# Encoder block with 32 experts: expert 0 as an ordinary loop, down biases at expert 16, ranks ahead of half of the bias turning

## What was changed

On TensorE, expert 0 becomes a loop like every other, read from the table before its first pass; the picks stay in it. Each pass now begins its spread with the outcome of the pass before, so GpSimd clears `GT` and `yrows` for the first one. The down biases are added ahead of the loop of expert 16. Four dummy matmuls (`keep_busy`) are gone, and the ranks and counts come between the turning of the gate biases and that of the up biases. The picks use another PSUM bank, on VectorE's side too.

```diff
             norms(4, 8, 6, D)
+            pool.wait_ge(oproj_done, 8)
+            pool.memset(GT, 0.0).then_inc(GT_ready, 1)
+            pool.memset(yrows, 0.0).then_inc(yrows_ready, 1)
             norms(5, 9, 8, D, 1)
...
-            for j, (b, landed) in enumerate(((bg, bg_in), (bu, bu_in))):
+
+            def turn_biases(j, b, landed):
+
                 pe.wait_ge(landed, 16)
                 for m in range(FC):
                     at = (j * FC + m) * E
                     last = pe.transpose(banks[3][:, at:at + E], rows_of(b, m), ident[0:E, 0:E])
-            last.then_inc(biases_done, 1)
-            keep_busy(4, TURNED_BANK)
+                return last
+
+            turn_biases(0, bg, bg_in)
             pe.wait_ge(r_step, R_SEL)
             pe.matmul(banks[1][:, 0:E], tri, sel[:, 0, :], start=True, stop=True)
...
+            turn_biases(1, bu, bu_in).then_inc(biases_done, 1)
             pe.wait_ge(xs_done, TC)
...
-                pe.wait_ge(GT_ready, n)
-                pe.wait_ge(yrows_ready, n)
+                pe.wait_ge(GT_ready, n + 1)
+                pe.wait_ge(yrows_ready, n + 1)
...
-                pe.wait_ge(residual_done, TC)
...
-            def one_pass(p, first, e):
+            def one_pass(p, e):
                 pe.wait_ge(xT_ready, p + 1)
-                gates_and_ups(e, first)
+                gates_and_ups(e, e == 0)
                 gather(p + 2)
-                if not first:
-                    pe.wait_ge(gu_biased, p)
                 turn_gu(p)
-                if first:
-                    down_biases()
-                else:
-                    spread(p)
+                spread(p)
                 turn_gates(p)
                 turn_x(p + 2)
                 pe.wait_ge(act_ready, p + 1)
-                pe.wait_ge(GT_ready, p + 1)
+                pe.wait_ge(GT_ready, p + 2)
                 downs(e)
 
             turn_x(1)
             turn_routes()
-            one_pass(0, True, 0)
+            pe.wait_ge(residual_done, TC)
             pe.wait_ge(tab_ready, 1)
-            end = passes_upto(0)
-            with pe.If(end > 1):
-                with pe.Fori(1, end) as p:
-                    one_pass(p, False, 0)
-            for e in range(1, E):
+            end = 0
+            for e in range(E):
+                if e == E // 2:
+                    down_biases()
                 start, end = end, passes_upto(e)
                 with pe.Fori(start, end) as p:
-                    one_pass(p, False, e)
+                    one_pass(p, e)
             spread(end, last=True)
```

More of the change, by code:

```diff
@@ L663, in _ @@
             last.then_inc(gains_turned, 1)
-            def keep_busy(n, bank=X_BANK):
-                for _ in range(n):
-                    pe.matmul(banks[bank][:, SEQ:SEQ + P], ident, ident, start=True, stop=True)
             def turn_rows(src, bank_of, chunks=range(KC)):
@@ L887, in picks @@
                 pe.wait_ge(r_step, R_PICK)
-                pe.matmul(banks[3][:, 128:128 + TABLE], ones[0:E, :], ohz[:, :], start=True, stop=True)
+                pe.matmul(banks[TURNED_BANK][:, 128:128 + TABLE], ones[0:E, :], ohz[:, :], start=True, stop=True)
                 for c in range(TC):
@@ L891, in picks @@
                         at = 192 + (2 * j + c) * TABLE
-                        last = pe.matmul(banks[3][:, at:at + TABLE], rT[:, j, c * P:(c + 1) * P], oh[:, :],
+                        last = pe.matmul(banks[TURNED_BANK][:, at:at + TABLE], rT[:, j, c * P:(c + 1) * P], oh[:, :],
                                          start=True, stop=True)
@@ L1255, in _ @@
             dve.wait_ge(p64_ready, 1)
-            step(dve.scalar_tensor_tensor(out=base[:, :], in0=banks[3][:, 128:128 + TABLE], scalar=float(SLOTS),
+            step(dve.scalar_tensor_tensor(out=base[:, :], in0=banks[TURNED_BANK][:, 128:128 + TABLE], scalar=float(SLOTS),
                                           in1=p64[:, :], op0=ALU.mult, op1=ALU.subtract))
-            pick = banks[3][:, 192:192 + 4 * TABLE].rearrange("p (j c q) -> p j c q", j=2, c=TC)
+            pick = banks[TURNED_BANK][:, 192:192 + 4 * TABLE].rearrange("p (j c q) -> p j c q", j=2, c=TC)
             step(dve.tensor_tensor(slot_p[:, :, :], pick[:, 0], base[:, :].unsqueeze(1).broadcast_to([P, TC, TABLE]),
```

## The program it belongs to

```python
x = x + mix @ w_out[l]
hf = rms_norm(x, ffn_norm[l]).reshape(B * S, D)
y = moe_ffn(hf, ...)          # top 4 of 32 experts
x = x + y
return rms_norm(x, final_norm)

# within moe_ffn
logits = (h @ w_router + b_router).astype(jnp.float32)
top_vals, top_idx = lax.top_k(logits, TOP_K)
gates = jax.nn.softmax(top_vals, axis=-1)
...
    g = xb @ w_gate[e] + b_gate[e]
    u = xb @ w_up[e] + b_up[e]
    g = jnp.minimum(g, SWIGLU_LIMIT)
    u = jnp.clip(u, -SWIGLU_LIMIT, SWIGLU_LIMIT)
    act = (u + 1.0) * (g * jax.nn.sigmoid(SWIGLU_ALPHA * g))
    return (act @ w_down[e] + b_down[e]) * wts[:, None]
```

## The kernel as it stood

| what | value |
|---|---|
| median of 3 runs | 1085.94 us (1082.31 to 1089.69) |
| the profiled execution's own time | 1088.11 us |
| its span in the profile | 1085.5 us |
| TensorE matmul busy | 907.1 us (84%) |
| VectorE busy | 229.6 us (21%) |
| ScalarE busy | 164.7 us (15%) |
| GpSimd busy | 14.3 us (1%) |
| mean granted TensorE clock | 0.932 |
| HBM read | 419.35 MB |
| mean DMA rate over the span | 387 GB/s |

### Profiler output for the unedited kernel

One profiled execution on the slowest core, in us unless ns is written; L12 is line 12 of the kernel. 1 busy time (PEld: TensorE's weight loads), 2 busy tenths in 40 slices (PEclk: granted clock), 3 DMA queues, 4 the chain that ended last, 5 costly groups with the idle time before them and its releaser, 6 DMA issues.

```text
span 1085.5 us, 17082 instructions
## 1 busy us (share of the span) xinstructions
PE 907.1 (84%) x6751; PEld 356.5 (33%) x6751; DVE 229.6 (21%) x670; ACT 164.7 (15%) x370; POOL 14.3 (1%) x36
## 2 busy tenths in 40 slices
PE   7999998999996996676679999998778666656997
PEld 4555453333332331221123333333223221211332
DVE  3245431222221121111112221222112110101222
ACT  1224331111110110000001111111111000000111
POOL 1200000000000000000000000000000000000000
PEclk9999988999999998878889999999999887878999
DMA  9964279979999999999999999999999999999995
GB/s 322 408 278 155 88 270 413 420 299 421 421 421 422 421 421 421 420 423 420 421 421 421 421 420 422 420 420 421 421 421 421 421 420 422 421 422 421 421 421 235
DMA packets 64383, 421.20 MB, mean 388 GB/s; under 512 B 8012, under 2 KB 9192, under 8 KB 15176
## 3 DMA queue, kind: packets, MB, share of 16 engines
q1 hardware_dynamic: 62656, 419.80, 93.9%
q10 hardware_dynamic: 1672, 0.62, 0.2%
HBM read 419.35 MB, written 1.05 MB: 387 GB/s over the span
## 4 chain that ended last, share of the span: by engine, by line
PE 41%; DMA 33%; SPq 18%; DVE 5%; issue 2%; ACT 1%; DVEq 0%; ACTq 0%; POOL 0%
DMA ring<-w_up 22%; SPq L392 17%; PE bank L921 16%; PE bank L937 8%; DMA ring<-w_down 5%; PE bank L702 4%; DMA acc<-w_up 3%; DMA wout_a<-w_up 3%; PE bank L867 2%; PE sums L702 2%; DVE wout_a L1282 1%; PE bank L775 1%; PE bank L950 1%; PE sums L775 1%; DVE wout_a L1291 1%
## 5 line engine op out<-in xcount | busy, mean ns | idle before, releaser
L921 PE MATMUL bank<-ring,wout_a 128*32 128x512 f32 x2792 | 397.9, 664 | 135.9 <-DMA ring<-w_up 108.2
L921 PEld LDWEIGHTS bank<-ring,wout_a 128*32 128x32 f32 x2792 | 116.3, 117 | 402.7 <-issue 401.3
L937 PE MATMUL bank<-ring,wout_a 128*32 128x512 f32 x1424 | 167.7, 600 | 21.1 <-DVE wout_a L1294 14.2
L1282 DVE TENSOR_TENSOR wout_a<-bank,qT_a 128x512 f32<-128x512 f32 x48 | 33.2, 692 | 703.8 <-PE bank L950 703.8
L634 ACT ACTIVATE wout_a<-bank 128x512 f32<-128x512 f32 x48 | 28.7, 597 | 503.0 <-PE bank L921 503.0
L967 PE MATMUL sums<-wout_a 64*128 64x512 f32 x384 | 95.4, 615 | 0.8 <-ACT wout_a L641 0.8
L937 PEld LDWEIGHTS bank<-ring,wout_a 128*32 128x32 f32 x1424 | 48.2, 110 | 106.9 <-issue 62.6
L641 ACT ACTIVATE wout_a<-bank 128x512 f32<-128x512 f32 x48 | 28.7, 598 | 192.9 <-PE bank L937 192.9
L867 PE MATMUL bank<-xs,wout_a 128*32 128x256 f32 x784 | 55.5, 396 | 0.6 <-DVE wout_a L1216 0.6
L921 PE MATMUL bank<-acc,wout_a 128*32 128x512 f32 x168 | 44.5, 655 | 0.0
L867 PEld LDWEIGHTS bank<-xs,wout_a 128*32 128x32 f32 x784 | 31.7, 117 | 38.5 <-issue 32.9
(11 more groups left out here) (191 smaller groups left out, 517.6 us busy)
## 6 DMA issues: line engine op xcount, KB each, us to landing
ring<-w_gate SPq DMA_DIRECT2D x128, 1024.0 KB, 26.1
ring<-w_down SPq DMA_DIRECT2D x117, 1024.0 KB, 26.0
ring<-w_up SPq DMA_DIRECT2D x105, 1024.0 KB, 26.7
acc<-w_up SPq DMA_DIRECT2D x12, 1024.0 KB, 26.3
wout_a<-w_up SPq DMA_DIRECT2D x11, 1024.0 KB, 27.5
ring<-w_in SPq DMA_DIRECT2D x9, 1024.0 KB, 15.4
wout_a<-w_down SPq DMA_DIRECT2D x6, 1024.0 KB, 25.1
acc<-w_down SPq DMA_DIRECT2D x5, 1024.0 KB, 26.6
```

Of the source, the lines that this page charges most:

```text
L921: last = pe.matmul(banks[ROWS_BANK][q * SLOTS:(q + 1) * SLOTS, :], x_k, unit(e, 2 * j + side)[:, at:at + 512], start=(k == 0), stop=(k == ...
L937: last = pe.matmul(banks[Y_BANK][q * SLOTS:(q + 1) * SLOTS, :], act_t[:, act_at(k):act_at(k) + SLOTS], unit(e, u)[:, at:at + 512], start=( ...
L1282: dve.tensor_tensor(gu.rearrange("p (b s) -> p b s", s=SLOTS), banks[TURNED_BANK][:, :].rearrange("p (b s) -> p b s", s=SLOTS), bias_e[:, ...
```

## A guess before measuring

The prediction took TensorE's chain up to expert 2's last pass, behind the weight stream's 7.1 us stop, to set the end. Its terms summed to -5.7 us, about -6 with some clock regained: 1080 us, range 1075.5 to 1085.5 us.

## On the chip

Run time stayed within half a per cent, down by 0.23%.

| what | before | after |
|---|---|---|
| median of 20 runs, us | 1085.09 (1082.31 to 1089.85) | 1083.28 (1081.23 to 1085.65) |
| ratio of after to before, 95% interval | | 0.9977 [0.9967, 0.9988] |
| profiled execution, us; its span | 1088.11; 1085.5 | 1082.82; 1080.9 |
| mean granted TensorE clock | 0.932 | 0.929 |

The change gained 1.8 us by the medians, and 2.5 us (1.3 to 3.6) by the ratio and its interval.

The account below looks back on a forecast made before the run.

Parts of the forecast that it names:

- Whatever shortens TensorE's chain moves the end by as much, up to 7 us: TensorE's chain up to expert 2's last pass: shortening it moves stream and end forward equally, up to about 7 us.
- Gap of 4.0 us gone: Between pass 0 and the first looped pass: TensorE's 4.00 us wait goes, as no branch is skipped; -4.0 us.
- The low clock behind it: After the old gap: granted clock 0.66 over 5 us cost 1.7 us; a small part counted as regained.
- Down biases, -1.7 us: On TensorE's chain: down biases of 3.70 us give way to a spread of 1.99 us; -1.7 us.
- at expert 16 the stream hides them: At expert 16, where the down biases move: the stream was to hide their time.
- Ranks 2.2 us earlier, of which 1.3 arrive: VectorE's 3.58 us wait for the ranks: ranks 2.2 us earlier, 1.3 arriving because ScalarE's bias copies come later; -1.3 us.
- Loop entry, +1.3 us: Ahead of pass 0: TensorE now reads the pass table and enters a loop; +1.3 us.
- The rival named in the prediction: Ahead of pass 0: loop entry itself costs 4.0 us, a gap opens, clock drops, old gap stays; end about 1089 us.

## Afterwards

### Why the gain was 1.8 us, not 6

**The main cause.** The stream of weights from memory stands still twice: at about 156 us, until the first 16 of pass 0's 64 gate and up matmuls, as the trace counts them, are done (its first block), and a second time at about 220 us, until TensorE's chain of passes frees a place. The end of this kernel is the time at which the stream restarts behind that first block, plus the length of the second stop, plus a nearly constant rest: in eight profiles of seven kernels the span less these two lay between 921.3 and 922.8 us. In the profile of the changed kernel the second stop is gone, but in an execution at the median of the kernel before that stop was 3.5 us long, not 7, and the change itself moved the restart back by 1.6 us (from 13.8 to 14.0 us behind the router's product in three profiles with the old code to 15.4 and 15.6 us in two with the new). That is -3.5 + 1.6 = -1.9 us, beside 1.8 us measured by the medians and 2.5 us by the ratio. That the two agree to 0.1 us is partly luck: the rest varies by 1.5 us from profile to profile, and it holds 0.7 us that the stream lost at expert 16 after the change. The runs agree in sign and rough size: with 24 of these 64 matmuls left out in each pass of experts 1 and 2, which takes the second stop away by other means, the change made the kernel 1.9 us slower (1080.15 to 1082.01 us).

**"Whatever shortens TensorE's chain moves the end by as much, up to 7 us": the binding wait was right, its size and what comes next were not.** With 24 of 64 gate and up matmuls left out in each pass of experts 1 and 2, the kernel before fell by 5.9 us to 1080.15 us, so TensorE's chain did set the end. The step that failed is the price: 7.1 us was the stop in one execution, 3.0 us above the median. A second profile of the same program, at 1085.09 us, shows a stop of 3.5 us. The 5.9 us that the four runs without the matmuls gained are more than that, so the usual length of the stop is known only roughly, as 3.5 us from a profile and about 6 us from medians. And once the stop is gone, the next limit is the stream itself: the same matmuls left out of the changed kernel moved its profile's span by +0.2 us, and its median by -1.3 us, to 1082.01 us. The forecast did not ask what would set the end then.

**Gap of 4.0 us gone: right in kind, wrong in size.** In the changed kernel pass 1 follows pass 0 without a gap, and with pass 0 put back as straight code the gap was there again (5.13 us) and no gain showed (1084.96 us). But the gap was 4.00, 1.63, 4.02 and 5.13 us in four profiles of kernels with a branch behind pass 0; the forecast took the first for all, and counted 4 us where the execution at the median lost 1.6. The low clock behind it went with the long gaps: the next 18 matmuls took 3.54 to 4.03 us behind 4.00 us and more, and 2.34 us behind 1.63 us, so an execution at the median had no slow clock there to win back. The Trainium skill, in the section "Instruction fetch mechanics" of the page "Runtime: NRT & Kernel Launch", says that a taken branch to code outside the window already fetched waits for a fetch by DMA. The traces agree with it. Among their DMA packets is one of the kind "instruction", of 16 KB, that starts at 174.82, 173.84, 176.01 and 172.81 us in the four profiles with the gap, and pass 1 begins 3.5 us after that start in each (3.47 to 3.56). It started 0.5 to 1.6 us after the end of pass 0 where the gap was long, and 1.8 us ahead of it where the gap was 1.63 us. In the four profiles with the loop such a packet starts only after pass 1 has begun, 0.5 us after in the changed kernel. The trace does not name the engine that a packet is for, so this is shown by the times alone.

**Down biases, -1.7 us, "at expert 16 the stream hides them": the first half was right.** From the start of the down biases to the down matmuls TensorE took 4.6 us before (164.47 to 169.06), and 2.9 us from the start of the spread after (167.25 to 170.13). At expert 16 they take 3.70 us in a row of passes in which TensorE again sets when places come free: between 635 and 650 us the stream fell to 397 and 402 GB/s, about 0.7 us of it lost (24/421 of 5 us and 19/421 of 10 us). In the five profiles with the down biases there it lost 0.6 to 1.5 us, and in the three without them nothing; the kernel before has

```profile
640.00:650.00 10.00, 10.00 (x96) 3.98 (x87) 1.19 (x3) 1.99 (x4) 0.00 (x0) 1.00 1.01 419
```

So the second half, that the stream hides them, failed. No run put the down biases back alone.

**Ranks 2.2 us earlier, of which 1.3 arrive: the first was nearly right at 1.9, the second was 0.6.** Counted from the router, the ranks came 1.9 us earlier, but ScalarE's copy of the gathered tokens only 0.6 us, since the biases' second half now comes after the ranks, and ScalarE then issues a load, copies the biases for 1.03 us and loads a table for 1.28 us. With the old order of bias turning and ranks put back in the changed kernel the time was 1083.67 us, the same within its interval.

**Loop entry, +1.3 us: the idle time was right, and its follow-up was missed.** TensorE idled 1.07 us ahead of pass 0. What the sum lacked is the clock. The first block of pass 0 took 3.64 us in all four profiles with the loop, and 2.51 to 2.90 us in all four with straight code: in the changed kernel the granted clock stood at 0.50, which is 1.2 GHz, until after 159 us; in the profile of the kernel before it rose at about 155 us. That block ends the stream's first stop. Counted from the router, it began 0.5 us later and took 1.1 us longer than in the profile of the kernel before, which makes up the 1.6 us of the restart. The Trainium skill, in the section "What's actually happening" of the page "TensorE: Matmul & The Clock Gate", says that the array's clock is gated by how busy it has lately been; the rows agree with its two levels, 0.50 and 1.00. How busy TensorE was does not by itself explain them here: with the four dummy matmuls put back ahead of the ranks, TensorE was busy without a break from 156 to 164 us and the granted clock was 0.50 throughout. These dummy matmuls did not bring the fast block back either (3.64 us with them), so the slow block goes with the loop's entry; which part of the entry, the table read, the idle time or the loop, was not separated.

The rival named in the prediction, that the gap is the price of entering any loop, so that one opens ahead of pass 0 and the old one stays, was half true: a small gap opened and the clock was low, but the old gap went.

### What to carry to other kernels

When a stream is stopped twice, removing the later stop makes the restart after the earlier one the limit: find the event that ends each stop, and price what the change does to both. Before a wait with no visible releaser goes into a sum, look at a second execution of the same program, and for packets of instructions among the DMA packets; here it was 4.00 us in one and 1.63 us in another, and the profiled one was 3 us slower than the median. Work taken off one tight chain should go to a place where the engine waits for data, not into another row of passes in which it sets the pace.

### What the hardware showed that was not expected

- The gap behind the branch varied from 1.63 to 5.13 us between executions, and ended each time 3.5 us after the start of a 16 KB packet of instructions. The kernel's spread went with it: 20 runs lay within 7.5 us before, and within 4.4 us once the branch was gone; with pass 0 put back as straight code, 10 runs again lay within 6.9 us.
- An idle time of about 1.1 us ahead of a block of matmuls went with 1.1 us more in the block itself, at the lower clock. In one execution the clock stayed at 0.50 for 8 us more in which TensorE was busy throughout, and the next 48 matmuls took 8.05 us instead of 5.36.
- The router's time varied by 1.5 us between profiles (the load behind its first product was issued between 142.56 and 144.01 us), and this too reached the end through the restart. In the changed kernel with the restart held back by 2.6 us, counted from the router, the router came 1.2 us earlier, so the stream restarted only 1.4 us later, and the span grew by 1.5 us.
